# Expert results stored in token order by indirect stores and read back plainly, in a two-layer mixer and mixture-of-experts kernel

## The diff under test

Results of expert e are stored by an indirect store of GpSimd to rows ordered by token, one set of rows for a token's first expert and one for its second; unused slots go to spare rows at the end. The rows come back by plain reads: at the end through 18 buffers from SyncE's queue, between the layers the first four tiles through four buffers from SyncE (added by VectorE or GpSimd), the others by an accumulating plain transfer from GpSimd's queue. The destination rows are worked out in the expert stage. The norms' constants become the bias of ScalarE's logarithm, and two small operations of the layer norm go from VectorE to ScalarE. The layer norm's scale and shift on VectorE become scalar_tensor_tensor. The modelled size of a conversion piece goes from 6 to 5 bytes an element. The output projection's weights of layer 1 are loaded after the first four tiles are back.

```diff
-    ygD = [... [NSLOT + 1, D] ...]
+    ygD = [... [4 * T + 4 + NSLOT, D] ...]
...
-        def powm(out, in_, n):
-            act(out, in_, AF.Ln)
+        def powm(out, in_, eps, scale=1.0):
+            act(out, in_, AF.Ln, bias=eps, scale=scale)
             act(out, out, AF.Exp, scale=-0.5)
...
-                ts(DVE, SMT(i, 0, 1), SMT(i, 13, 14), LN_EPS, ALU.add)
             def sB(r, i):
-                powm(SMT(i, 14, 15), SMT(i, 0, 1), 1)
-                stt(DVE, SMT(i, 15, 16), SMT(i, 12, 13), -1.0, SMT(i, 14, 15), ALU.mult, ALU.mult)
+                act(SMT(i, 0, 1), SMT(i, 12, 13), AF.Identity, scale=-1.0)
+                powm(SMT(i, 14, 15), SMT(i, 13, 14), eps_ln)
+                act(SMT(i, 15, 16), SMT(i, 0, 1), AF.Identity, scale=SMT(i, 14, 15))
...
-                tt(VP, xtile(i), xtile(i), lnp(goff, goff + D), ALU.mult)
-                tt(VP, xtile(i), xtile(i), lnp(goff + D, goff + 2 * D), ALU.add)
+                vt(xtile(i), xtile(i), lnp(goff, goff + D), ALU.mult)
+                vt(xtile(i), xtile(i), lnp(goff + D, goff + 2 * D), ALU.add)
...
-                       w=[ewD[l].rows(2 * e + h, 2 * e + h + 1), tok[k].rows(0, 1)], r=after, size=64 * 12288 * 6)
+                       w=[ewD[l].rows(2 * e + h, 2 * e + h + 1), tok[k].rows(0, 1)], r=after, size=64 * 12288 * 5)
...
+        def yrow(yg, k, i):
+            r0 = 1 + k * (T + 1) + i * 128
+            return yg.ap[r0:r0 + 128, :]
         def c_gather(k, i, yg):
-            em.gather_add(xtile(i).ap, yg.ap, gc.ap, ...)
+            em._dma(POOL, lambda e: e.dma_start(out=xtile(i).ap, in_=yrow(yg, k, i), accum_op=ALU.add), ...)
...
             if l > 0:
+                stg = [View(wbuf, 16384 + k * 2 * D, F32, D) for k in range(4)]
+                for i in range(4):
+                    for k in range(2):
+                        c, g = k * NT + i, stg[(2 * i + k) % 4]
+                        em.dma(SP, g().ap, yrow(ygD[l - 1], k, i), "dh%d" % ((2 * i + k) % 4), ...)
+                    for k in range(2):
+                        vt(xtile(i), stg[(2 * i + k) % 4](), xtile(i), ALU.add)
+                load_layer_weights(l, only=[4])
                 for (t0, nb) in MBLOCKS:
                     for k in range(2):
-                        for i in range(t0 // 128, (t0 + nb) // 128):
+                        for i in range(max(4, t0 // 128), (t0 + nb) // 128):
                             c_gather(k, i, ygD[l - 1])
...
-                    em.dma(SP, yg.ap[r0:r0 + nj, :], yb(0, D, nj).ap, "dy%d" % (yi % 4), w=[yg.rows(r0, r0 + nj)],
-                           r=[yb(0, D, nj)])
+                    ic = ysl(s * CT + j, s * CT + j + 1, 0, nj)
+                    em.scatter(yg.ap, ic.ap, yb(0, D, nj).ap, "dy%d" % (yi % 4), w=[yg.rows(r0, r0 + nj)],
+                               r=[yb(0, D, nj), ic, yg.rows(NSLOT, NSLOT + 2)], size=nj * 4096)
...
-                load_layer_weights(l + 1)
+                load_layer_weights(l + 1, only=range(4))
...
-        gbuf = [View(wbuf, k * 2 * D, F32, D) for k in range(12)]
+        gbuf = [View(wbuf, k * 2 * D, F32, D) for k in range(12)] + [View(xy, k * 2 * D, F32, D) for k in range(6)]
         def f_gather(r, i):
             for k in range(2):
-                g = gbuf[(r % 6) * 2 + k]
-                em.gather(g().ap, yg.ap, gc.ap, "dg%d" % c, w=[g()], r=[yg.rows(0, NSLOT + 1), gc])
+                g = gbuf[(r % 9) * 2 + k]
+                em.dma(SP, g().ap, yrow(yg, k, i), "dh%d" % ((r % 9) * 2 + k), w=[g()], r=[yg.rows(0, NSLOT + 2)])
```

More of the change, by code:

```diff
@@ L532, in build @@
     out_d = nc.dram_tensor("out", [TM, D], F32, kind="ExternalOutput").ap()
-    xgD = Dram(nc.dram_tensor("xg", [NSLOT + 2 * T, GW // 2], F32, kind="Internal").ap(), "xg")
-    ygD = [Dram(nc.dram_tensor("yg%d" % l, [NSLOT + 1, D], F32, kind="Internal").ap(), "yg%d" % l) for l in range(L)]
+    xgD = Dram(nc.dram_tensor("xg", [NSLOT + 2 * T + 2, GW // 2], F32, kind="Internal").ap(), "xg")
+    ygD = [Dram(nc.dram_tensor("yg%d" % l, [4 * T + 4 + NSLOT, D], F32, kind="Internal").ap(), "yg%d" % l) for l in range(L)]
     ewD = [Dram(nc.dram_tensor("ew%d" % l, [NE, 128, 12288], BF16, kind="Internal").ap(), "ew%d" % l) for l in range(L)]
@@ L560, in build @@
                     "dz", "dyz0", "dyz1", "dsc0", "dsc1", "dew0", "dew1", "dxg0", "dxg1", "dy0", "dy1", "dy2", "dy3",
-                    ] + ["dg%d" % k for k in range(2 * NT)]
+                    ] + ["dg%d" % k for k in range(2 * NT)] + ["dh%d" % k for k in range(18)]
         for l in range(L):
@@ L564, in build @@
                                                   "dwgp0", "dwup0", "dwdp0", "dwgp1", "dwup1", "dwdp1",
-                                                  "dwn0", "dwn1", "dwn2", "dwn3", "dwn4")]
+                                                  "dwn0", "dwn1", "dwn2", "dwn3", "dwn4", "dzr")]
         sems = {k: st.enter_context(nc.semaphore(k)) for k in semnames}
@@ L597, in build @@
         sm = sb("sm", 308)
-        cry = sb("cry", 38)
+        cry = sb("cry", 40)
         def SG(k, nb):
@@ L615, in build @@
         gsl = sb("gsl", 6)
+        ysl = sb("ysl", 6, I32)
         sci = sb("sci", 2 * NT, I32)
@@ L622, in build @@
         onesb = sb("onesb", 128, BF16)
+        cntn = lambda e: rb(8 * 64 + 48 + e, 8 * 64 + 49 + e)
         xgS = [(lambda a, c, o=o: xy(o + a, o + c)) for o in (6156, 0)]
@@ L690, in cpy @@
                 em.op(E, lambda e: e.tensor_copy(out=out.ap, in_=in_.ap), w=[out], r=[in_])
-        def powm(out, in_, n):
-            act(out, in_, AF.Ln)
+        eps_ln, eps_rms = cry(38, 39), cry(39, 40)
+        def powm(out, in_, eps, scale=1.0):
+            act(out, in_, AF.Ln, bias=eps, scale=scale)
             act(out, out, AF.Exp, scale=-0.5)
@@ L775, in rms_group @@
             ve = S(TM0 + 1, 0, nb)
-            ts(DVE, ve, B[4](0, nb), 1.0 / 256.0, ALU.mult, RMS_EPS, ALU.add)
-            powm(ve, ve, nb)
+            powm(ve, B[4](0, nb), eps_rms, 1.0 / 256.0)
             for j in range(2):
@@ L797, in build @@
         em.op(DVE, lambda e: e.memset(ones().ap, 1.0), w=[ones()])
+        em.op(DVE, lambda e: e.memset(eps_ln.ap, LN_EPS), w=[eps_ln])
+        em.op(DVE, lambda e: e.memset(eps_rms.ap, RMS_EPS), w=[eps_rms])
         em.op(DVE, lambda e: e.memset(onesb().ap, 1.0), w=[onesb()])
@@ L872, in build @@
         x_in(4, [xgD.rows(0, 2000)])
[L873 to L876, removed]
+        for k in range(2):
+            em.dma(SP, ygD[0].ap[1 + k * (T + 1):129 + k * (T + 1), :].rearrange("p (h d) -> p h d", h=4),
+                   gov(0, 256).ap.rearrange("p (o d) -> p o d", o=1).to_broadcast([128, 4, 256]), "dyz0",
+                   w=[ygD[0].rows(NSLOT + k, NSLOT + k + 1)], r=[gov(), xtile(NT - 1)], group_left=1 - k, size=128 * 4096)
         for e in PRE:
@@ L882, in build @@
             em.dma(POOL, wmD.ap[h * 32:(h + 1) * 32, :], wm_d[1, h * 32:(h + 1) * 32, :], "dew%d" % k,
-                   w=[wmD.rows(h, h + 1), tok[k].rows(0, 1)], r=[gtok.rows(NT - 1, NT)], size=32 * 24576 * 6)
+                   w=[wmD.rows(h, h + 1), tok[k].rows(0, 1)], r=[gtok.rows(NT - 1, NT)], size=32 * 24576 * 5)
         def win(kc, c0, c1):
@@ L913, in build @@
             return nc
+        def yrow(yg, k, i):
+            r0 = 1 + k * (T + 1) + i * 128
+            return yg.ap[r0:r0 + 128, :]
         def c_gather(k, i, yg):
             c = k * NT + i
-            gc = gai(2 * i + k, 2 * i + k + 1)
-            em.gather_add(xtile(i).ap, yg.ap, gc.ap, "dg%d" % (i + NT * k), w=[xtile(i), gtok.rows(i, i + 1)],
-                          r=[yg.rows(0, NSLOT + 1), gc, xtile(i)])
+            em._dma(POOL, lambda e: e.dma_start(out=xtile(i).ap, in_=yrow(yg, k, i), accum_op=ALU.add), "dg%d" % c,
+                    [xtile(i), gtok.rows(i, i + 1)], [yg.rows(0, NSLOT + 2), xtile(i), gtok.rows(0, 4)], 0, 128 * 8192)
         nblk = len(MBLOCKS)
@@ L959, in g2 @@
                     em.op(DVE, lambda e: e.bn_aggr(out=q(6, 8).ap, in_=q(0, 6).ap), w=[q(6, 8)], r=[q(0, 6)])
-                    ts(DVE, q(8, 9), q(7, 8), LN_EPS, ALU.add)
                 def g3(r, i):
                     pUV, pS_, sl, u_sb, vn, yg, q, vb, pT = g_bufs(r)
-                    powm(q(9, 10), q(8, 9), 1)
+                    powm(q(9, 10), q(7, 8), eps_ln)
                 def g4(r, i):
@@ L984, in g6 @@
                     stt(DVE, q(18, 19), q(16, 17), q(16, 17), q(17, 18), ALU.mult, ALU.add)
-                    ts(DVE, q(18, 19), q(18, 19), RMS_EPS, ALU.add)
                 def g7(r, i):
                     pUV, pS_, sl, u_sb, vn, yg, q, vb, pT = g_bufs(r)
-                    powm(q(19, 20), q(18, 19), 1)
+                    powm(q(19, 20), q(18, 19), eps_rms)
                     stt(DVE, vb(256, 512), yg, q(19, 20), bc3(512, 768), ALU.mult, ALU.mult)
@@ L1044, in CPS_section @@
                 ve = S(TM0 + 2, 0, nb)
-                ts(DVE, ve, B[4](0, nb), 1.0 / 256.0, ALU.mult, LN_EPS, ALU.add)
```

(57 more changed lines are left out.)

## The program it belongs to

```python
for l in range(DEPTH):                                   # 2 layers
    m = hybrid_mixer(x, ...)                             # projection, four head groups, projection
    x = layer_norm(ALPHA * x + m, ln1_g[l], ln1_b[l])
    f = grouped_moe(x, router_w, router_b, exp_w_gate[l], exp_w_up[l], exp_w_down[l])
    x = layer_norm(ALPHA * x + f, ln2_g[l], ln2_b[l])

def grouped_moe(x, ...):                                 # x: 4 x 4096 tokens of 1024 float32
    # best of 4 groups for each token, its two best of 16 experts, softmax over the two
    for e in range(N_EXPERTS):
        h = jax.nn.silu(xt @ w_gate[e]) * (xt @ w_up[e])
        y = y + dense_gates[:, e:e + 1] * (h @ w_down[e])

def layer_norm(x, g, b):
    mu = jnp.mean(xf, -1, keepdims=True)
    var = jnp.mean(jnp.square(xf - mu), -1, keepdims=True)
    return (xf - mu) * lax.rsqrt(var + LN_EPS) * g + b
```

## Where the time went without the edit

| | before |
|---|---|
| time, median of 3 runs (lowest, highest) | 1987.7 us (1980.74, 2018.14) |
| profiled execution: time, span of its slowest core | 1989.45 us, 1988.4 us |
| busy: TensorE / VectorE / ScalarE / GpSimd | 1346.5 / 1041.1 / 647.8 / 483.9 us |
| queue q0 (software): MB, share of 16 DMA engines | 166.16, 47.7% |
| queue q1 (hardware): MB, share of 16 DMA engines | 167.23, 25.5% |
| 950 to 1000 us: PE, POOL busy; DMA share; GB/s | 2.94, 42.70 us; 1.05; 204 |
| 1900 to 1950 us: PE, DVE, POOL busy; DMA share; GB/s | 0.00, 48.10, 46.29 us; 0.69; 237 |

### Its profile

One profiled execution on the slowest core, in us unless ns is written; L12 is line 12 of the kernel. 1 busy time (PEld: TensorE's weight loads), 2 busy tenths in 40 slices (PEclk: granted clock), 3 DMA queues, 4 the chain that ended last, 5 costly groups with the idle time before them and its releaser, 6 DMA issues.

```text
span 1988.4 us, 25285 instructions; the slowest of 8 cores (1950.5 to 1988.4 us)
## 1 busy us (share of the span) xinstructions
PE 1346.5 (68%) x7520; PEld 684.4 (34%) x7520; DVE 1041.1 (52%) x2538; ACT 647.8 (33%) x1146; POOL 483.9 (24%) x357
## 2 busy tenths in 40 slices
PE   2678776876629798976066869686865968989200
PEld 1333332333315354543032323332433545545100
DVE  1266667586623233233279585848772423323596
ACT  1245444533402121111155354544531211122122
POOL 4012222213250000000865303031310000000597
PEclk8788887987859999998596889899986989999655
DMA  9956886666677999998983564683234999998563
GB/s 186 259 165 84 120 105 98 96 98 159 149 191 192 249 245 236 238 251 264 188 171 64 117 96 86 112 133 54 87 123 119 242 234 223 260 259 245 197 214 135
DMA packets 78772, 335.15 MB, mean 169 GB/s; under 512 B 10776, under 2 KB 22688, under 8 KB 62880
## 3 DMA queue, kind: packets, MB, share of 16 engines
q0 software_dynamic: 26384, 166.16, 47.7%
q1 hardware_dynamic: 52240, 167.23, 25.5%
HBM read 362.80 MB, written 147.19 MB: 256 GB/s over the span
## 4 chain that ended last, share of the span: by engine, by line
PE 35%; DMA 21%; issue 15%; DVE 15%; ACT 7%; POOL 4%; SPq 2%; another core or an unknown queue 1%; DVEq 0%; ACTq 0%; POOLq 0%
PE pb L643 31%; DMA s_xy<-xg 10%; DMA yg<-s_scr 4%; DMA s_wbuf<-exp_w 2%; ACT s_scr L652 2%; SPq L451 2%; DVE s_scr L656 2%; DMA s_wbuf<-ew 2%; DMA s_xtok<-x 2%; PE pT L1316 2%; ACT s_xtok L652 1%; ACT L652 1%; DVE s_scrb L671 1%; POOL s_xtok L681 1%
## 5 line engine op out<-in xcount | busy, mean ns | idle before, releaser
L643 PE MATMUL pb<-s_xy,s_wbuf 128*128 128x352 bf16 (+3 forms) x3008 | 663.1, 338 | 108.9 <-ACT s_scr L686 24.4
L643 PEld LDWEIGHTS pb<-s_xy,s_wbuf 128*128 128x128 bf16 x3008 | 281.9, 101 | 348.1 <-issue 189.1
L643 PE MATMUL pb<-s_wbuf,s_xy 128*128 128x512 bf16 x792 | 256.1, 419 | 41.2 <-DVE s_xy L671 18.3
L643 PE MATMUL pb<-s_wbuf,s_scrb 128*128 128x512 bf16 (+1 forms) x768 | 236.9, 399 | 36.3 <-DMA s_wbuf<-ew 22.0
L663 DVE TENSOR_SCALAR s_scr<-pb,s_gsl 128x512 f32<-128x512 f32 (+1 forms) x192 | 135.2, 744 | 195.1 <-PE pb L643 143.7
L656 POOL TENSOR_TENSOR s_xtok<-s_xtok,s_lnp 128x1024 f32<-128x1024 f32 x68 | 166.6, 2451 | 184.5 <-ACT s_xtok L652 119.2
L1316 PE MATMUL pT<-s_identb,s_xy 128*128 128x128 bf16 (+1 forms) x768 | 136.9, 225 | 72.0 <-DMA s_xy<-xg 42.6
L656 DVE TENSOR_TENSOR s_scrb<-s_scr,pb 128x352 bf16<-128x352 f32 x128 | 63.7, 517 | 226.9 <-PE pb L643 226.6
L688 ACT COPY s_xy<-pT 128x1024 bf16<-128x1024 bf16 (+1 forms) x96 | 90.2, 940 | 269.8 <-PE pT L1316 264.0
L451 POOL DMA_DIRECT2D s_wbuf<-exp_w x42 | 22.4, 533 | 615.5 <-PE pb L643 451.0
L652 ACT ACTIVATE s_scr<-pb 128x352 f32<-128x352 f32 (+3 forms) x148 | 68.0, 475 | 309.9 <-PE pb L643 221.9
(11 more groups left out here) (123 smaller groups left out, 1774.1 us busy)
## 6 DMA issues: line engine op xcount, KB each, us to landing
ew<-exp_w POOLq DMA_DIRECT2D x36, 1536.0 KB
s_wbuf<-ew SPq DMA_DIRECT2D x54, 1024.0 KB, 16.1
s_wbuf<-exp_w POOLq DMA_DIRECT2D x42, 1024.0 KB, 14.4
yg<-s_scr SPq DMA_DIRECT2D x64, 512.0 KB, 15.2
s_xy<-xg SPq DMA_DIRECT2D x32, 516.0 KB, 13.4
yg<-s_scr SPq DMA_DIRECT2D x32, 384.0 KB, 20.8
xg<-s_gov SPq DMA_DIRECT2D x2, 5808.0 KB, 30.5
s_xtok<-x SPq DMA_DIRECT2D x17, 512.0 KB, 11.8
```

The source lines that it names most:

```text
L643: em.op(PE, lambda e: e.matmul(out.ap, lhsT.ap, rhs.ap, start=start, stop=stop), w=[out], r=[lhsT, rhs])
```

## A guess before measuring

It took shared GpSimd and VectorE work to bound the end, with transfers not undoing the gain, and GpSimd's issue of gathers the layer boundary. Sum: 1987.7 - 28 - 12 - 3 = 1945 us, range 1905 to 2005.

## Measured

Run time went down by 2.8%.

| | before | changed |
|---|---|---|
| time, median of 5 runs (lowest, highest) | 1995.37 us (1980.74, 2018.14) | 1938.94 us (1918.57, 1990.05) |
| ratio, 95% interval | 1 | 0.9722 [0.9668, 0.9776] |
| median of the cores' spans in the profiled execution | 1965.0 us | 1919.3 us (cores 4 to 7) |

The kernel is 2.8% faster.

The account below looks back on a forecast made before the run.

Parts of the forecast that it names:

- 28 at the end: After the last expert: gathers become SyncE's plain reads, work respread over GpSimd and VectorE, 26 us; buffers and earlier read, 2.
- 12 at the layer boundary: Between the layers: plain reads of the first four tiles start at once, the rest need no row list; 12 us.
- 3 from the norm constants: In the mixers: constants folded into ScalarE shorten many small chains by a tenth or two of a microsecond each; 3 us.
- 0 from the conversion pieces: Closer weight conversions end earlier, but nothing was seen that waits for them; 0 us.
- 0 in the expert stage: Result stores move to GpSimd's queue beside weight conversions, SyncE's queue gets emptier; taken as 0, with a wide margin.
- Spread over both engines again, s solves (42.2 - s)/2.65 + (14.9 - s)/1.8 = 0: After the last expert: work shared at 2.65 us an operation on GpSimd and 1.8 on VectorE saves s, 26 us.
- The strongest way to the other side: Expert stage: stores land behind conversions, result buffers run out, 96 us lost against 43 gained, 2040 us; chance of slower 0.17.

Follow-up runs that it names:

- storage part alone: Kernel before with only scattered stores in token order, plain reads back, 18 buffers and four staged tiles; norms and conversion pieces as before: ratio 0.9966.
- norm part alone: Kernel before with only constants as bias of ScalarE's logarithm, two small layer norm operations on ScalarE, scalar_tensor_tensor for scale and shift: ratio 1.0125.

## Afterwards

### Why the prediction was right in its sum, and wrong in its terms

The forecast was 1945 us, from 1987.7, with a gain of 43 us: 28 at the end, 12 at the layer boundary, 3 from the norm constants, 0 from the conversion pieces, 0 in the expert stage. Measured were 1938.94 us against 1995.37, a ratio of 0.9722 [0.9668, 0.9776], and in the profiled executions a span shorter by 46 us (1965.0 to 1919.3, medians of cores). The main cause, by stages: with results stored in token order and read plainly, the layer boundary shrank from 56.1 to 35.8 us and the end from 131.1 to 116.8; with the conversion pieces issued closer together, the mixer of layer 0 ended at 558.2 instead of 575.9 us. With the storage part alone the boundary took 36.6 and the end 117.8 us, and with the norm part alone or the spacing alone they stayed at 55.6 and at 129.2 and 133.5, so these two belong to the storage part. With the old spacing (modelled size 6 instead of 5) put back in the changed kernel the mixer of layer 0 was at 580.8 us again, and all of it was lost between the last router scatter, which sends the last token rows to the slot list, and the first turn of expert rows (39.0 us, against 13.2 with the change and 23.1 before), so that stretch belongs to the spacing. The scatter itself came at 545.2 us with the change, 541.8 with the old spacing put back and 550.4 before; these 5 to 9 us no run assigns to one part. That the sum came out within a few us of the spans' 46 is luck: the end gave 14 us less than forecast, the boundary 8 and the first mixer, put at nearly nothing, 18 more.

- **The end: right mechanism, half the size (28 forecast, 14 measured).** The step that failed was "Spread over both engines again, s solves (42.2 - s)/2.65 + (14.9 - s)/1.8 = 0". It kept each engine's duration while it filled both. In the traces an operation of 128x1024 float32 with two inputs in SBUF takes 1.17 us on VectorE and 2.34 us on GpSimd when it runs alone, and in the changed kernel up to 3.4 us on either when they overlap; 1.17 + 2.34 is 3.5, about what taking turns would give. Before, GpSimd spent 42.2 us of the end issuing gathers, and VectorE's medians there were 1.22 us; with GpSimd filled with arithmetic they were 2.2 and 2.5 us. With all 64 operations on VectorE alone none took over 1.23 us and the end took 102.6 us, 14 less than with both engines: they take turns. The Trainium skill says this outright, in "SBUF — State Buffer", section "Who interferes with whom": a VectorE instruction with two SBUF inputs contends with a GpSimd instruction that reads SBUF, and the ports that they share are an exclusive lock. The traces agree, with the 3.4 us above.
- **The boundary: right mechanism, sized too low (12 forecast, 20 measured).** The 12 us, for plain reads of the first four tiles from another queue and no row list, were a guess without a sum, and the norms behind the reads were left out of it. The chain of waits lost two accumulating gathers of 9.2 and 13.4 us and their issue, and plain reads land in 5 to 6 us each: on core 6 the reads took 18.7 us instead of 26.6. The larger part came after them: the norms of the first three tiles, one after another for 30.0 us before, had 16.9 us left after the last read, because the first began while the others were still being read.
- **The conversion pieces: wrong.** "I see nothing that waits for them: 0" looked for a reader of the converted weights. What waits is another transfer: with the old spacing in the changed kernel two 1.5 MB pieces went out at 540.4 and 556.6 us on core 6, around the first load of expert rows, which took 28.8 us; with the new spacing the last went out at 496.3 us, and the load took 4.2. With the last piece alone held back until the rows had landed, and the old spacing kept, one piece was left beside the load, which took 13.2 us, and 13 of the 22.6 us that the old spacing had cost came back. The rest lies in the same stretch, from the last router scatter to the first turn (20.5 us, against 13.2); that the piece left there holds it fits these numbers, but it was not moved by itself.
- **The constants: no gain of their own.** Forecast were 3 us, from many small chains in the mixers. The norm part alone, constants and all, gave 1.5 us in the first mixer and 1.9 at the end and cost 5 in the second mixer, with a ratio of 1.0125 [1.0021, 1.023]. Its first mixer came to the last router scatter 11 us earlier (539.6 against 550.4 us) and then met two conversion pieces: from there to the first turn it took 35.8 us instead of 23.1. One execution of each shows this, with cores up to 27 us apart at that scatter, so the 11 us are not secure.
- **The expert stage: right.** It stayed within about 3 us in both layers, though VectorE's waits for results under way rose from 37.8 to 59.6 us in layer 0. The strongest way to the other side, stores that fall behind weight conversions, didn't come about: with the storage part alone the stages took 349.8 and 338.0 us against 353.7 and 342.6.

What the prediction didn't consider is that the parts don't add. Alone, the storage part has a ratio of 0.9966 [0.9915, 1.0017], the spacing 1.0017 [0.9976, 1.0059] and the norm part 1.0125, none of them a clear gain; together they have 0.9722. The difference lies mostly in one stage: each part alone makes the mixer of layer 1 longer (528.0, 521.8 and 511.5 us against 506.2), and all together leave it at 507.9. With storage and norm part it is 501.6, so the norm part is worth 26 us there once the storage part is in. A scheduler orders all operations of a layer anew from modelled costs whenever one is edited; that its order is what differs is likely, but no run here isolates it, and why that mixer gets longer is open. It is not the collision of the first mixer: in every kernel here the first turn comes 7.7 to 8.4 us after the last router scatter of layer 1.

### What to carry to other kernels

Before work is spread over VectorE and GpSimd, read the shortest and the longest duration of the same operation: where they differ by about the other engine's duration, as here, the two take turns, and the faster one alone may be quicker than both. A background transfer has a price even if nothing waits for its result: look at what is issued beside its last piece. Where a scheduler reorders everything, cut the span at marks and compare stage by stage, and try the parts together and alone, since a gain in one stage may be given back in the next.

### What the runs showed of the hardware that was not expected

- An indirect store of up to 128 rows of 4 KB costs GpSimd 0.96 us; the 96 of them ran beside weight conversions on the same software queue, and the expert stages stayed at 352 and 346 us.
- A load of expert rows (0.5 MB, with 0.2 MB behind it) took 4.2 us with no conversion beside it, 13.2 with one 1.5 MB conversion piece and 28.8 with two, though the load goes through SyncE's queue and the pieces through GpSimd's. The Trainium skill says in "DMA: Bandwidth & Descriptors", section "SWDGE vs HWDGE vs iDMA", that transfers of GpSimd's software kind and of SyncE's hardware kind feed different queues inside a DMA engine, which takes them in turn; whether that accounts for a load seven times as long, no run here shows.
- With GpSimd silent, 64 operations of 128x1024 float32 on VectorE took 1162 to 1226 ns, a spread of 5%; in the changed kernel, with GpSimd in the same memory, 1166 to 3427 ns.
